# Own rows in two DMAs around the first weight tile, forget weights inside the parameters, and finer waits for TensorE

## The diff under test

- The own rows (`x_own`, 544 KB) are loaded as k 0 to 3, then, after the first weight tile, k 4 to 7.
- The forget weights are no longer a DMA of GpSimd's queue: they are 64 more columns of `params`.
- The first two weight tiles are split into high and low parts in pieces of k: 0, 1, and 2 to 3.
- `h_ready` counts every k, and in the first blocks TensorE waits per k and per piece.
- The value blocks use six PSUM banks, 4, 5, 6, 7, 0, 1, instead of four.
- The order of early work is changed on TensorE (blocks (0, 0), (0, 1), (1, 0), then the statistics), ScalarE and VectorE.

```diff
+VALUE_BANKS = [4, 5, 6, 7, 0, 1]
-    DENSE.append((("vb", _c, _n), 4 + _i % 4, "dve"))
+    DENSE.append((("vb", _c, _n), VALUE_BANKS[_i % 6], "dve"))
 LAST_VALUES = DENSE[-1][0]
 for _j in range(8):
     DENSE.append((("q", _j), _j % 3, "act"))
...
+        PIECES[_i] = [(0, 1), (1, 2), (2, 4)] if _i in (CH["vb", 0], CH["vb", 1]) else [None]
+        _pieces += len(PIECES[_i])
+        LOW_COUNT[_i] = _pieces
...
-            sp.dma_start(x_first[:, :, :], xown_d.rearrange("p (k n) -> p k n", k=KD)).then_inc(own_landed, 16)
+            own_rows = xown_d.rearrange("p (k n) -> p k n", k=KD)
+            sp.dma_start(x_first[:, 0:4, :], own_rows[:, 0:4, :]).then_inc(own_landed, 16)
...
+                if i == CH["vb", 0]:
+                    sp.dma_start(x_first[:, 4:KD, :], own_rows[:, 4:KD, :]).then_inc(own_rest_landed, 16)
...
-            g.dma_start(wf_raw[:, :, :], wf_d.rearrange("p (k h) -> p k h", k=KD)).then_inc(wf_landed, 16)
...
@@ TensorE @@
-                pe.wait_ge(h_ready, x + 1)
+                if x > 1 or c:
+                    pe.wait_ge(h_ready, KD * (x + 1))
                 hi, lo = v_part(w_hi, c), v_part(w_lo, c)
                 for k in range(KD):
-                    if x == 0 and k % 4 == 0:
-                        parts_ready(CH["vb", 2 * c + k // 4])
+                    if x < 2 and c == 0:
+
+                        pe.wait_ge(h_ready, KD * x + k + 1)
+                    if x == 0:
+                        i = CH["vb", 2 * c + k // 4]
+                        for y, piece in enumerate(PIECES[i]):
+                            if k % 4 == (piece[0] if piece else 0):
+                                pe.wait_ge(lo_done, LOW_COUNT[i] - len(PIECES[i]) + y + 1)
...
             value_block(0, 0)
-            pe.wait_ge(sums_ready, 1)
+            value_block(0, 1)
+            value_block(1, 0)
+            statistics(0)
             nc.tensor.matmul(ps[:, 2, 0:OWN], ones[:, :], own_sum[:, :], start=True, stop=True).then_inc(own_spread, 1)
-            value_block(0, 1)
-            statistics(0)
-            value_block(1, 0)
+            value_block(1, 1)
             statistics(1)
-            value_block(1, 1)
...
@@ ScalarE @@
-            high(0)
+            high(0, range(4))
             split_hi(CH["vb", 0])
+            high(0, range(4, KD))
             split_hi(CH["vb", 1])
             high(1)
-            square(0)
-            square(1)
             split_hi(CH["vb", 2])
             split_hi(CH["vb", 3])
+            square(0)
             high(2)
+            square(1)
+            a.wait_ge(dve_fill, 1)
+            token_root(0)
             a.wait_ge(own_spread, 1)
-            a.wait_ge(dve_fill, 1)
             nc.scalar.activation(root[:, :], ps[:, 2, 0:OWN], ACT.Sqrt, scale=1.0 / D, bias=eps[:, :]).then_inc(root_ready, 1)
-            token_root(0)
             square(2)
+            high(3)
             token_root(1)
-            high(3)
...
@@ VectorE: the low parts of the own rows and of the first two weight tiles go in the same pieces; the rest @@
             low(1)
-            summed(0)
-            summed(1)
             split_lo(CH["vb", 2])
             split_lo(CH["vb", 3])
+            summed(0)
+            low(2)
+            summed(1)
             token_inverse(0)
             v.wait_ge(bv_landed, 16)
...
             values_taken(0, 0)
-            prepared(2)
+            summed(2)
+            low(3)
             token_inverse(1)
             values_taken(0, 1)
             values_taken(1, 0)
             values_taken(1, 1)
-            prepared(3)
+            summed(3)
```

More of the change, by code:

```diff
@@ L175 @@
 CACHE_INDEX = {}
-LOW_COUNT = {}
+LOW_COUNT, PIECES = {}, {}
+_pieces = 0
 for _i, _name in enumerate(CHUNKS):
@@ L180 @@
     if is_split(_i):
-        LOW_COUNT[_i] = len(LOW_COUNT) + 1
+        PIECES[_i] = [(0, 1), (1, 2), (2, 4)] if _i in (CH["vb", 0], CH["vb", 1]) else [None]
+        _pieces += len(PIECES[_i])
+        LOW_COUNT[_i] = _pieces
 N_UNITS = 2 + HEADS
@@ L198 @@
 N_CONST = sum(w for _, w in CONST.values())
-PAR = dict(g_mix=0, g_ffn=8, g_final=16, b_q=24, b_gate=32, b_ka=48, b_va=49, b_kb=50, sinks=55, sink_rows=63)
-N_PAR = 64
+PAR = dict(g_mix=0, g_ffn=8, g_final=16, b_q=24, b_gate=32, b_ka=48, b_va=49, b_kb=50, sinks=55, sink_rows=63, w_forget=64)
+N_PAR = 64 + KD * HEADS
 def build_program():
@@ L216, in build_program @@
     wts_d = dram_in("weights", [N_CHUNKS, P, 1024])
-    wf_d = dram_in("w_forget", [P, KD * HEADS])
     const_d = dram_in("consts", [P, N_CONST])
@@ L265, in build_program @@
         par = place("par", [P, N_PAR])
+        wf_raw = par[:, PAR["w_forget"]:N_PAR].rearrange("p (k h) -> p k h", k=KD)
         eps = place("eps", [P, 1])
@@ L312, in build_program @@
         assert KV0 + 4 * KD * (3 * OWN + DEC) + 4 * OWN + 4 * 3 * P <= V0
-        wf_raw = place("wf_raw", [P, KD, HEADS], at=V0 + 4 * 4 * OWN)
         window_mask = place("window_mask_sb", [P, 2 * P], at=A0)
@@ L368, in build_program @@
         landed = [new_sem(f"landed{s}") for s in range(WIDE_RING)]
-        own_landed, smp_landed = new_sem("own_landed"), new_sem("smp_landed")
+        own_landed, own_rest_landed, smp_landed = new_sem("own_landed"), new_sem("own_rest_landed"), new_sem("smp_landed")
         const_landed, par_landed = new_sem("const_landed"), new_sem("par_landed")
-        wf_landed, bv_landed, mask_landed = new_sem("wf_landed"), new_sem("bv_landed"), new_sem("mask_landed")
+        bv_landed, mask_landed = new_sem("bv_landed"), new_sem("mask_landed")
         late_landed = new_sem("late_landed")
@@ L440, in raw_free @@
             if CHUNKS[i][0] == "x":
-                return h_ready, CHUNKS[i][1] + 3
+                return h_ready, KD * (CHUNKS[i][1] + 3)
             return pe_dense, CHUNK_EVENT[i]
@@ L883, in split_hi @@
                 a.wait_ge(*landed_at(i))
-                nc.scalar.copy(half_of(w_hi, i), raw_part(i)).then_inc(hi_done, 1)
+                for piece in PIECES[i]:
+                    ks = slice(*piece) if piece else slice(None)
+                    nc.scalar.copy(half_of(w_hi, i)[:, ks, :], raw_part(i)[:, ks, :]).then_inc(hi_done, 1)
             def queries(i):
@@ L907, in square @@
                     a.wait_ge(own_landed, 16)
+                    a.wait_ge(own_rest_landed, 16)
                     nc.scalar.activation(sq[:, 0, :], x_first[:, :, :].rearrange("p k n -> p (k n)"), ACT.Square).then_inc(squared, 1)
@@ L916, in square, with high @@
                     nc.scalar.activation(sq[:, x % 2, 0:KD * P], w_raw[:, RAW_SLOT[i], :], ACT.Square).then_inc(squared, 1)
-            def high(x):
+            def high(x, ks=range(KD)):
                 c0, w = TILE[ORDER[x]]
                 if x == 0:
-                    a.wait_ge(par_landed, 16)
-                    a.wait_ge(own_landed, 16)
+                    a.wait_ge(own_rest_landed if ks[0] else own_landed, 16)
                     src = x_first
@@ L930, in high @@
                     src = k8(w_raw, RAW_SLOT[i])
-                for k in range(KD):
+                for k in ks:
                     nc.scalar.activation(h_hi[:, k, c0:c0 + w], src[:, k, 0:w], ACT.Copy, scale=par[:, PAR["g_mix"] + k:PAR["g_mix"] + k + 1]).then_inc(h_hi_done, 1)
@@ L950, in _ @@
             nc.scalar.activation(root_tok[:, 15:16], one[:, :], ACT.Square)
-            a.wait_ge(wf_landed, 16)
+            a.wait_ge(par_landed, 16)
             nc.scalar.copy(v_part(w_hi, 0)[:, :, 2 * P:2 * P + HEADS], wf_raw[:, :, :]).then_inc(wf_hi_done, 1)
-            high(0)
+            high(0, range(4))
             split_hi(CH["vb", 0])
+            high(0, range(4, KD))
             split_hi(CH["vb", 1])
             high(1)
-            square(0)
-            square(1)
             split_hi(CH["vb", 2])
             split_hi(CH["vb", 3])
+            square(0)
             high(2)
+            square(1)
+            a.wait_ge(dve_fill, 1)
+            token_root(0)
             a.wait_ge(own_spread, 1)
-            a.wait_ge(dve_fill, 1)
             nc.scalar.activation(root[:, :], ps[:, 2, 0:OWN], ACT.Sqrt, scale=1.0 / D, bias=eps[:, :]).then_inc(root_ready, 1)
-            token_root(0)
             square(2)
+            high(3)
             token_root(1)
-            high(3)
             square(3)
@@ L1158, in split_lo @@
             def split_lo(i):
-                v.wait_ge(hi_done, SPLIT_INDEX[i] + 1)
-                nc.vector.tensor_tensor(half_of(w_lo, i), raw_part(i), half_of(w_hi, i).bitcast(F32), ALU.subtract).then_inc(lo_done, 1)
+                for y, piece in enumerate(PIECES[i]):
+                    v.wait_ge(hi_done, LOW_COUNT[i] - len(PIECES[i]) + y + 1)
+                    ks = slice(*piece) if piece else slice(None)
+                    nc.vector.tensor_tensor(half_of(w_lo, i)[:, ks, :], raw_part(i)[:, ks, :], half_of(w_hi, i)[:, ks, :].bitcast(F32), ALU.subtract).then_inc(lo_done, 1)
             def summed(x):
@@ L1174, in summed, with low @@
```

(24 more changed lines are left out.)

## What the kernel has to compute

```python
h = rmsnorm(x, g_mix)
z = h @ w_in + b_in            # q, k, v of two branches, forget logits, gates
ya = sink_attention(qa, ka, va, ...)      # sliding window, 8 heads, 2 kv heads
yb = fox_attend(qb, kb, vb, cumsum(log_sigmoid(f)), ...)   # forgetting attention, 8 heads
x = x + (sigmoid(ga) * (ya @ w_oa) + sigmoid(gb) * (yb @ w_ob)) @ w_out
x = x + swiglu(rmsnorm(x, g_ffn)); y = rmsnorm(x, g_final)
```

## The kernel as it stood

| | |
|---|---|
| time, median of 3 | 386.19 us (386.14 to 386.55) |
| profiled execution | 385.36 us |
| its span, slowest core | 383.8 us (cores: 381.9 to 383.8) |
| PE busy | 361.6 us, 94% |
| DVE busy | 162.4 us, 42% |
| ACT busy | 116.3 us, 30% |
| chain that ended last | PE 92%, DMA 2%, ACT 2%, DVE 2%, issue 1% |
| idle before line 539 | 13.6 us, ended by DVE w_lo L1160 |
| x_first<-x_own | 544 KB, 6.9 us from issue to landing |

### One profiled run, no edit

One profiled execution on the slowest core, in us unless ns is written; L12 is line 12 of the kernel. 1 busy time (PEld: TensorE's weight loads), 2 busy tenths in 40 slices (PEclk: granted clock), 3 DMA queues, 4 the chain that ended last, 5 costly groups with the idle time before them and its releaser, 6 DMA issues.

```text
span 383.8 us, 8398 instructions; the slowest of 8 cores (381.9 to 383.8 us)
## 1 busy us (share of the span) xinstructions
PE 361.6 (94%) x3085; PEld 346.2 (90%) x3085; DVE 162.4 (42%) x406; ACT 116.3 (30%) x286; POOL 18.3 (5%) x38
## 2 busy tenths in 40 slices
PE   0599999999999999999989999999999999999993
PEld 0599999999999999966778899999999999999993
DVE  3879999403319884433451224313212212111113
ACT  2968730245330416433534330113000000110000
POOL 0110000000100001510000000110000000000000
PEclk9999999999999999999999999999999999999998
DMA  6968131289400000999994399999999888999101
GB/s 166 257 221 283 57 110 55 76 281 271 144 0 2 0 2 5 290 332 304 341 325 166 131 263 333 343 338 340 301 323 281 275 297 277 287 281 295 50 2 58
DMA packets 22040, 78.34 MB, mean 204 GB/s; under 512 B 2856, under 2 KB 2984, under 8 KB 21864
## 3 DMA queue, kind: packets, MB, share of 16 engines
q1 hardware_dynamic: 20880, 74.46, 61.0%
q0 software_dynamic: 1120, 3.34, 3.3%
HBM read 76.18 MB, written 1.61 MB: 203 GB/s over the span
## 4 chain that ended last, share of the span: by engine, by line
PE 92%; DMA 2%; ACT 2%; DVE 2%; issue 1%; DVEq 0%; ACTq 0%; POOLq 0%
PE ps L552 40%; PE ps L869 11%; PE ps L539 10%; PE ps L541 9%; PE ps L540 9%; PE ps L690 2%; PE ps L659 2%; PE ps L718 2%; DMA wf_raw<-w_forget 2%; PE ps L766 1%; PE ps L825 1%; PE ps L712 1%; ACT h_hi L932 1%; PE ps L617 1%; PE ps L806 1%
## 5 line engine op out<-in xcount | busy, mean ns | idle before, releaser
L552 PE MATMUL ps<-h,w_raw 128*128 128x136 f32 x704 | 81.9, 279 | 0.0
L552 PEld LDWEIGHTS ps<-h,w_raw 128*128 128x128 f32 x704 | 81.7, 190 | 0.0
L539 PE MATMUL ps<-w_hi,h_hi 128*128 128x264 f32 (+3 forms) x144 | 42.7, 297 | 13.6 <-DVE w_lo L1160 13.6
L552 PE MATMUL ps<-h_own,w_raw 128*128 128x136 f32 x384 | 47.1, 281 | 0.1
L552 PEld LDWEIGHTS ps<-h_own,w_raw 128*128 128x128 f32 x384 | 45.3, 190 | 1.4 <-issue 1.2
L541 PE MATMUL ps<-w_hi,h_lo 128*128 128x264 f32 (+3 forms) x144 | 41.8, 290 | 0.0
L540 PE MATMUL ps<-w_lo,h_hi 128*128 128x264 f32 (+3 forms) x144 | 41.7, 290 | 0.0
L869 PE MATMUL ps<-act,w_raw 128*128 128x136 f32 x352 | 40.9, 279 | 0.0
L869 PEld LDWEIGHTS ps<-act,w_raw 128*128 128x128 f32 x352 | 40.8, 190 | 0.0
L539 PEld LDWEIGHTS ps<-w_hi,h_hi 128*128 128x128 f32 (+1 forms) x144 | 27.4, 190 | 13.6 <-issue 13.6
L539 PE MATMUL ps<-h_hi,w_hi 128*128 128x384 f32 (+1 forms) x112 | 36.7, 328 | 0.0
(11 more groups left out here) (244 smaller groups left out, 441.5 us busy)
## 6 DMA issues: line engine op xcount, KB each, us to landing
w_raw<-weights SPq DMA_DIRECT2D x132, 512.0 KB, 6.6
w_raw<-x_tiles SPq DMA_DIRECT2D x7, 512.0 KB, 6.1
window_bias_sb<-window_bias POOLq DMA_DIRECT2D x1, 1024.0 KB, 7.0
x_first<-x_own SPq DMA_DIRECT2D x1, 544.0 KB, 6.9
x_own_sb<-x_own POOLq DMA_DIRECT2D x1, 544.0 KB, 11.2
y<-y_sb SPq DMA_DIRECT2D x2, 272.0 KB, 2.1
bv_rows<-b_values POOLq DMA_DIRECT2D x1, 260.0 KB, 8.0
x_smp<-x_sample_rows SPq DMA_DIRECT2D x1, 256.0 KB, 9.1
```

What stands on the lines that cost most here:

```text
L539: nc.tensor.matmul(out, l_hi, r_hi, start=start, stop=False)
L552: last = nc.tensor.matmul(ps[:, DENSE[n][1], 0:OWN] if out is None else out, w[:, k, :], x[:, y, 0:OWN], start=y == 0, stop=y == len(kts) - 1)
```

## A guess before measuring

The prediction took TensorE to bound the kernel: value blocks 3.6 us earlier, then 4.0 us idle ahead of the first query group, sum +0.4, for 386.6 us, range 385.3 to 389.0.

## Measured

Run time stayed within half a per cent, up by 0.49%.

The changed kernel takes 387.54 us (median of 6, 386.82 to 388.76). On the same chips the kernel before takes 385.85 us (median of 6). The ratio is 1.0049, 95% interval 1.0028 to 1.0069: 0.5% slower. The profiled execution took 388.76 us, the longest of the six; its slowest core took 387.1 us.

The account below looks back on a forecast made before the run.

Parts of the forecast that it names:

- The start: TensorE's first matmul, at 13.6 us before, comes near 10.0 to 10.3; value blocks run about 3.6 us earlier, ending near 66.7.
- The wait on the shared bank: Ahead of the first query group, TensorE idles 4 us until VectorE has taken the values of the last tile's first block.
- VectorE's move: VectorE takes the last tile's first-block values about 1.2 us earlier, so the first query group starts at 70.7 against 70.3.
- The clock: Further risk behind the 4 us gap: matmuls at 0.22 us instead of 0.12 add 2 to 2.6 us, giving 388.5 to 389.
- the forecast's sum of +0.4 us: Up to the first query group: value blocks earlier, -3.6 us, plus TensorE's idle time, +4.0, gives +0.4.
- The other side: VectorE's queue moves up 2.5 us or more, query group starts near 69.3, 385.2 us; faster by over 0.2% had chance 0.15.

## Looking back

### Why the prediction was right on the mechanism, and where it was short

The prediction gave 386.6 us, range 385.3 to 389.0, with 0.43 for no change and 0.42 for slower. Measured: 387.54 us, 0.5% slower: inside the range, 0.9 us above the likeliest time, and not the outcome given the highest chance, no change.

**The main cause.** The change lets TensorE start 4.5 us earlier, but it also puts the last tile's value blocks on PSUM banks 0 and 1, which the first two query groups use. The first query group then waits for VectorE to take the last values, 4.1 us on the slowest core, and the granted clock falls to 0.50 in that wait or just behind it. With only the last tile's two blocks moved to banks 4 and 5 the changed kernel is 0.95% faster than the one before (ratio 0.9905, 382.79 us) instead of 0.5% slower; with the six banks put alone into the kernel before, that kernel becomes 0.5% slower (ratio 1.0052). Moving the two blocks is worth 5.6 us by these ratios. About 1.5 of them are the clock, by the changed kernel with 20 useless matmuls in the gap (ratio 1.0011); the remaining 4.1, by subtraction, are the wait.

**The start: right, sized small.** Foreseen was a first matmul at 10.0 to 10.3 us; it came at 9.08, against 13.62. The first weight tile had been put at 9.3 us, from the bytes ahead of it, and landed at 7.92. The pieces were to keep up with TensorE; the first one of the second weight tile did not quite (its matmul came at 12.11 us for 11.85), and the value blocks ended 4.05 us earlier, for 3.6 foreseen.

**The wait on the shared bank: right.** A wait of 4 us ahead of the first query group was foreseen; it was 4.09 on the slowest core and 2.4 to 3.6 on the others. That the size came out so exactly is luck in part: TensorE's value blocks ended 0.5 us earlier than foreseen (66.24 for 66.7), which lengthens the wait, and the query group started 0.4 us earlier than foreseen (70.33 for 70.7), which shortens it. The step behind it was that VectorE, not TensorE, sets the end of this stretch. VectorE was busy in 18.58 of the 20 us from 40 to 60 in the kernel before, and its 2.28 us for the window bias lay ahead of the last values. With that one addition moved behind the values the changed kernel ran at a ratio of 0.9925.

**VectorE's move: right, sized small.** It was to take the last values 1.2 us earlier; it took them at 69.51 instead of 71.43, 1.9 earlier, which is also the mean over the eight cores. The bank, however, came free 0.8 us after VectorE began on these values, for the 0.5 us assumed. So the first query group was to start 0.4 us later than before and started 0.04 later. By this sum alone the kernel would have been level, not slower.

**The clock: the step that failed.** The fall of TensorE's pace in the gap was named as a further risk, priced at 2 to 2.6 us, and left out of the likeliest time. It was the usual case: in the profiled execution the mean granted clock was down on seven of eight cores (0.986 to 0.993), and the time is that of the slowest core. It cost core 6 3.3 us: from the first query matmul to the end that core needs 316.8 us, core 0, which kept its clock, 313.6, and the kernel before 313.5. The other cores that lost the clock paid 1.5 to 3.4 us. With 20 useless matmuls in the gap, which hold the clock while VectorE still sets the start of the query groups, the changed kernel went from a ratio of 1.0049 to 1.0011: the clock is worth 1.5 us of the median, and without it the kernel is level with the one before, as the forecast's sum of +0.4 us had said. The Trainium skill, TensorE: Matmul & The Clock Gate, section "What's actually happening", says that the throttled state is the default and that activity releases the throttle. The trace agrees: 0.50 from 70 to 76 us with TensorE at work, 1.00 afterwards.

**The other side.** Faster was to come from VectorE's queue moving up by 2.5 us or more. It moved up by 1.9. On core 6 alone VectorE also idled 0.96 us for the value bias, which landed late there:

```profile
23.84 0.23 DVE L1215 SCALAR_TENSOR_TENSOR f_tok<-ps,inv_tok,bv_rows 128x8 f32<-128x8 f32 x1 [0.96 <-DMA bv_rows<-b_values]
```

That fits core 6 taking the last values 0.8 to 1.6 us later than the other seven, which have no such wait; that it is the cause is not shown. On average over the other seven VectorE moved up by some 2 us, still short of 2.5.

### What to carry to other kernels

When an engine is made to start earlier, look for the first place where it needs something of an engine that was not sped up, a PSUM bank above all: read when the bank's last user is emptied, not only how many banks there are. The Trainium skill, Perfetto Trace Analysis, section "Matmuls", advises to let independent groups rotate through different banks so that one group's evacuation overlaps the next group's matmuls; here the rotation over six did remove a wait of 1.2 us near 28 us, and its last turn met the next stage's first banks and cost 4.1 us. A wait on TensorE is to be priced with the clock that it may lose behind it, on the slowest of all cores: here up to 3.3 us on top of 4.1 in one execution, and 1.5 us of the median.

### What the runs showed of the hardware that was not expected

- The granted clock fell in short waits, and not in all of the same length. In the changed kernel a wait of 2.4 us (core 0) left it at a mean of 0.998, one of 2.6 us (core 3) brought it to 0.990. With the six banks alone in the kernel before, it fell after waits of 1.8 and 2.1 us, and held on the cores that waited 1.7. With the window bias moved behind the last values, waits of up to 1.6 us left it at 0.995 or more.
- The record of the granted clock reads 1.00 in the first block of the kernel before, while its 24 matmuls took 5.38 us, 0.22 us each, and the same form took 0.12 us soon after. Matmul pace, not this record, shows the slow state there. In the gap studied here record and pace agree.
- The clock stayed down for longer than the wait that brought it down: on core 6 of the changed kernel the wait was 4.1 us, and the clock was down until 76 us, nearly 6 us after TensorE had begun to work again.
- The clock could fall after the wait was over. On core 7 of the changed kernel TensorE was back at work at 69.41 us; the clock was 1.00 from 69 to 70, 0.83 from 70 to 71 and 0.50 from 71 to 74. A full clock at the first matmul behind a wait does not say that the wait was free.
